# Eight modulation chunks move from the feed-forward stage to the attention heads of a fused transformer step

**Profile.** One profiled execution on the slowest core, in us unless ns is written; L12 is line 12 of the kernel. 1 busy time (PEld: TensorE's weight loads), 2 busy tenths in 40 slices (PEclk: granted clock), 3 DMA queues, 4 the chain that ended last, 5 costly groups with the idle time before them and its releaser, 6 DMA issues.

```text
span 1023.5 us, 10323 instructions; the slowest of 8 cores (1008.2 to 1023.5 us)
## 1 busy us (share of the span) xinstructions
PE 863.7 (84%) x3902; PEld 683.2 (67%) x3902; DVE 791.4 (77%) x969; ACT 493.7 (48%) x589; POOL 41.6 (4%) x64
## 2 busy tenths in 40 slices
PE   0197797799988978899797869999899999999995
PEld 0176676597866768766575647776677777766773
DVE  3777676768776888847698878888888887887886
ACT  0223223433344423222376436777577777766673
POOL 1000000031000110000000000003000000000001
PEclk9996787899998989979899778999899999999998
DMA  8999999999998998963589699998799999999992
GB/s 266 339 327 314 299 326 303 335 279 338 334 325 304 300 353 282 290 219 124 206 290 355 203 319 348 332 330 328 255 336 336 339 331 331 342 333 326 340 367 102
DMA packets 44482, 309.68 MB, mean 303 GB/s; under 512 B 5648, under 2 KB 5776, under 8 KB 7440
## 3 DMA queue, kind: packets, MB, share of 16 engines
q1 hardware_dynamic: 41616, 298.87, 86.8%
q0 software_dynamic: 2240, 10.00, 3.3%
q10 hardware_dynamic: 576, 0.15, 0.1%
HBM read 306.61 MB, written 2.39 MB: 302 GB/s over the span
## 4 chain that ended last, share of the span: by engine, by line
PE 39%; DMA 32%; DVE 20%; ACT 7%; issue 2%; SPq 0%; DVEq 0%; ACTq 0%
DMA raw<-in_wstream 32%; PE banks L935 10%; DVE wlo L709 9%; PE banks L937 9%; PE banks L936 9%; DVE acc L728 6%; ACT whi L535 4%; PE banks L1208 2%; PE banks L1119 1%; PE banks L1095 1%; PE banks L1094 1%; PE banks L1106 1%; ACT xg L572 1%; PE banks L1154 1%; PE banks L1093 1%
## 5 line engine op out<-in xcount | busy, mean ns | idle before, releaser
L535 ACT ACTIVATE whi<-raw 128x1024 fp32r<-128x1024 f32 x370 | 379.5, 1056 | 377.9 <-DMA raw<-in_wstream 318.9
L709 DVE TENSOR_TENSOR wlo<-raw,whi 128x1024 fp32r<-128x1024 f32 x370 | 446.1, 1242 | 114.1 <-ACT whi L535 109.1
L728 DVE SCALAR_TENSOR_TENSOR acc<-raw,conds,acc 128x512 f32<-128x512 f32 x348 | 238.0, 746 | 28.8 <-DMA raw<-in_wstream 28.4
L935 PE MATMUL banks<-whi,h2h 128*128 128x512 f32 x352 | 150.9, 429 | 22.4 <-DVE wlo L709 21.1
L937 PE MATMUL banks<-whi,h2l 128*128 128x512 f32 x352 | 144.0, 409 | 0.0
L936 PE MATMUL banks<-wlo,h2h 128*128 128x512 f32 x352 | 144.0, 409 | 0.0
L935 PE MATMUL banks<-whi,hx 128*128 128x512 f32 x176 | 77.3, 439 | 34.2 <-DVE hx L820 20.5
L935 PEld LDWEIGHTS banks<-whi,h2h 128*128 128x128 f32 x352 | 69.3, 197 | 45.9 <-DVE wlo L709 26.8
L936 PEld LDWEIGHTS banks<-wlo,h2h 128*128 128x128 f32 x352 | 69.6, 198 | 18.1 <-issue 2.4
L937 PEld LDWEIGHTS banks<-whi,h2l 128*128 128x128 f32 x352 | 69.3, 197 | 17.1
L935 PE MATMUL banks<-whi,fh 128*128 128x512 f32 x176 | 71.9, 408 | 7.6 <-DVE wlo L709 7.2
(11 more groups left out here) (188 smaller groups left out, 1049.9 us busy)
## 6 DMA issues: line engine op xcount, KB each, us to landing
raw<-in_wstream SPq DMA_DIRECT2D x284, 1024.0 KB, 8.8
xg<-in_xkeys POOLq DMA_DIRECT2D x4, 1024.0 KB, 13.0
rpbr<-in_rpb POOLq DMA_DIRECT2D x8, 144.0 KB, 8.2
xs<-in_xown POOLq DMA_DIRECT2D x1, 1024.0 KB, 6.8
out_y<-xs SPq DMA_DIRECT2D x4, 256.0 KB, 2.2
ropek<-in_rope_keys POOLq DMA_DIRECT2D x1, 512.0 KB, 13.0
V<-in_vc POOLq DMA_DIRECT2D x1, 512.0 KB, 18.5
KTt<-in_kcT POOLq DMA_DIRECT2D x1, 512.0 KB, 8.9
```

Of the source, the lines that this page charges most:

```text
L535: A(whi[:, m % HALVES, :], raw[:, n % SLOTS, x * 1024:(x + 1) * 1024], ACT.Copy).then_inc(hi_ready, 1)
L709: W.tensor_tensor(wlo[:, m % HALVES, :], raw[:, n % SLOTS, x * 1024:(x + 1) * 1024], whi[:, m % HALVES, :].bitcast(f32), ALU.subtract).the ...
L728: ins = W.scalar_tensor_tensor(out=a, in0=w, scalar=c, in1=a, op0=ALU.mult, op1=ALU.add)
L935: mm(out, ah, bh, start=first, stop=False)
```

**Timings so far.**

| what | value |
|---|---|
| time, median of 3 (lowest to highest) | 1024.72 us (1016.52 to 1028.22) |
| span of the profiled execution, slowest core | 1023.5 us |
| spans of the 8 cores | 1008.2 to 1023.5 us |
| TensorE matmul busy | 863.7 us (84%) |
| VectorE busy | 791.4 us (77%) |
| ScalarE busy | 493.7 us (48%) |
| weight stream, 284 issues from SyncE | 8.8 us from issue to landing (median) |
| read from HBM | 306.61 MB, 302 GB/s over the span |
| chain that ended last | PE 39%, DMA 32%, DVE 20%, ACT 7% |

**Computes.**

```python
m = silu(cond) @ w_mod + b_mod                      # 2048 -> 6 x 2048, one vector for all tokens
shift1, scale1, gate1, shift2, scale2, gate2 = split(m, 6)
z = (x * (1 + scale1) + shift1) @ w_in
o = concat(neighbourhood_attention(z), latent_attention(z))   # 8 + 8 heads
x = layernorm(alpha * x + gate1 * (o @ w_o), ln1_g, ln1_b)
h = x * (1 + scale2) + shift2
gate, up = split(h @ w_gu)                          # 2048 -> 2 x 5632
y = layernorm(alpha * x + gate2 * ((silu(gate) * up) @ w_down), ln2_g, ln2_b)
```

**Patch.** The eight chunks of the last group no longer stand between the w_gu chunks. All twelve groups are now spread over the steps ahead of the output projection, and the account gives a step of a latent head the weight 5.0 in place of 2.6 (and 2.6 in place of 1.6 for the last three steps, which only finish heads). The fold and modcol of the last group stand behind the first w_o chunk, where those of the group before it stood; two waits name the last group accordingly.

```diff
-LATE_GROUP = NGROUPS - 1
...
     if s[0] == "attend":
-        return 2.4 if s[1] < NH else 2.6 if s[1] < 2 * NH else 1.6
+        return 2.4 if s[1] < NH else 5.0 if s[1] < 2 * NH else 2.6
...
-    spread = len(mods) - 8
+    spread = len(mods)
     pe = 4.0
     ratio = CHUNK * (spread + sum(s[0] in ("w", "raw") for s in rest)) / (pe + sum(pe_work(s) for s in rest))
...
-        while dma + CHUNK <= pe * ratio and len(mods) > 8:
+        while dma + CHUNK <= pe * ratio and mods:
             take(1)
             dma += CHUNK
             if sums:
                 S.append(sums.pop())
-    take(len(mods) - 8)
+    take(len(mods))
...
         if n == 0:
-            S += [("fold", LATE_GROUP - 1), ("modcol", LATE_GROUP - 1), ("rowmm", 0, 0), ("rowmm", 0, 1)]
+            S += [("fold", NGROUPS - 1), ("modcol", NGROUPS - 1), ("rowmm", 0, 0), ("rowmm", 0, 1)]
...
-    for n in range(8):
-        after.setdefault(n + 1, []).append(("mod",) + mods[n])
-    after.setdefault(10, []).append(("fold", LATE_GROUP))
-    after.setdefault(12, []).append(("modcol", LATE_GROUP))
...
-                        pe.wait_ge(modcol_ready, LATE_GROUP)
+                        pe.wait_ge(modcol_ready, NGROUPS)
```

**Forecast.** Prediction: DMA transfers bound the stretch behind the first layer norm, and VectorE becomes the limit of the later latent heads. 1024.7 - 24 + 10 = about 1010 us, between 998 and 1021 us.

**Outcome.** The kernel now needs 0.89% less time.

The changed kernel takes 1013.39 us (median of 20 runs) against 1026.66 us before (20 runs, the same chip): a ratio of 0.9911, 95% interval 0.9886 to 0.9937, so about 9 us less. The profiled execution after is the shortest of its 20, 1007.52 us; its stages are therefore compared one by one, and not by its span.

The account below looks back on a forecast made before the run.

Parts of the forecast that it names:

- What the chunks cost where they left: Behind the first layer norm, DMA 97% busy: eight full transfers, 26 us, less perhaps 2; about 24 us go.
- Where they arrive: Up to the latent heads nearly the same pace holds; the eight chunks land there, roughly one more for each head.
- VectorE becomes the limit there: Latent heads, 464.5 to 490 us: four more chunks want 11.9 us, VectorE is idle 7.0, so heads stretch about 5 us.
- What that costs: Latent heads up to the output projection: 5 us, 2 us and 3 us, added to about 10 us more.
- 5 us for the later ones: Four latent heads from 464.5 to 490 us: four more chunks on VectorE stretch them by about 5 us.
- 2 us for the earlier ones: From 435 to 460 us: VectorE's 13 us idle nearly takes the other four chunks; 2 us allowed.
- the later folds and the longer queue: Up to the output projection: 3 us allowed for later folds and a longer queue on VectorE.
- The way to a slower kernel: All heads: TensorE waits for VectorE, clock 0.70 or below, heads about 10 us, not 6.4; some 20 us more, near 1030.

**Why the prediction was right on the time and wrong on what the heads pay.**

**The cause.** The kernel became 0.9% faster because eight 1 MB transfers left a place where every transfer delayed the products, and it kept only about a third of that, because the attention heads and the way up to the layer norm became 18 us longer. From the first layer norm to the first SiLU the kernel took 58.5 us before and 33.1 us after, 25.4 us less. With VectorE's steps for these chunks cut to 16 columns and the chunks left where they were, this stretch still took 56.2 us: the transfers set it. With the schedule's weights of the latent heads put back to 2.6 and 1.6, which spreads the same chunks otherwise ahead of the output projection, it was 32.6 us: the place of arrival does not matter for it.

**The time: in the range, helped by the width of the range.** The forecast was 1010 us, 14 us less, between 998 and 1021; 1013.39 us was measured. By the stages the move took away 25.4 us and brought 18.0, where the prediction had 24 and 10, and a range of 11 to 12 us to each side has room for a miss of 8. The ratio of 0.9911 is faster by under 1%, which had a chance of 0.27, and not faster by over 1%, which had 0.64.

**What the chunks cost where they left: right.** The prediction took eight transfers at 322 GB/s, 26 us less 2; the trace gave 25.4 us. The Trainium skill, page "DMA: Bandwidth & Descriptors", section "Specifications", gives a limit of about 358 GB/s from HBM for a core. By it the eight chunks would be worth 23.4 us, an estimate from the page; the trace shows 340 GB/s from 600 to 640 us in core 2 of both kernels, at a DMA share of 0.99 before and 1.00 after, a little below it.

**Where they arrive: right, in the latent heads.** In both kernels 78 modulation chunks stand ahead of the first latent head; from there to the output projection it is 10 before and 18 after. The prediction also said that VectorE becomes the limit there. With the last fold in the heads put behind them, the last three intervals between the starts of heads are 7.5, 7.9 and 7.4 us, against 6.4 us before, and in each TensorE waits 1.1 to 1.7 us for VectorE; that is this limit, 1.0 to 1.5 us for each head, near the 5 us that the prediction had for four. Core 1 of that kernel, the turned products of three heads on TensorE:

```profile
463.99 1.35 PE L1116 MATMUL banks<-PTL,Vm 128*128 128x128 f32 x10 [1.24 <-DVE olL L751]
471.94 1.35 PE L1116 MATMUL banks<-PTL,Vm 128*128 128x128 f32 x10 [1.67 <-DVE olL L751]
479.35 1.35 PE L1116 MATMUL banks<-PTL,Vm 128*128 128x128 f32 x10 [1.13 <-DVE olL L751]
```

**What that costs: wrong, 10 us forecast, 18 us measured.** The step that failed is the pricing of the heads: 5 us for the later ones, 2 us for the earlier ones, and 3 us for "the later folds and the longer queue". The heads took 13.7 us more and the way to the layer norm 4.3 us more. The fold, the sum of `acc` over the partitions on TensorE, was priced as a short piece of work, inside those 3 us. The kernel before shows a higher price: in its core 2 the head that holds a fold takes 8.0 us and the next one 10.8, where later heads take 6.4. Moving the last group forward draws the fold of the group before it in among the heads, and behind that fold the clock falls. Core 6 after, TensorE, scores left out:

```profile
463.20 1.35 PE L1114 MATMUL banks<-PTL,Vm 128*128 128x128 f32 x10 [1.24 <-DVE olL L749]
468.10 1.38 PE L1101 MATMUL banks<-diag,prL 128*128 128x128 f32 x10
471.14 1.35 PE L1114 MATMUL banks<-PTL,Vm 128*128 128x128 f32 x10 [1.67 <-DVE olL L749]
473.70 3.31 PE L1149 MATMUL banks<-ones,acc 128*128 128x1 f32 x16 [1.20 <-DVE acc L723]
483.52 2.50 PE L1101 MATMUL banks<-diag,prL 128*128 128x128 f32 x10
```

TensorE waits 1.24 and 1.67 us for VectorE in two heads and keeps its clock (1.38 us for ten products at 468.10). Then it waits 1.20 us at the fold, the fold itself takes 3.31 us in place of about 1.8, and the ten products that took 1.38 us take 2.50: the clock is at 1.2 GHz, half of 2.4. The interval around the fold is 12.5 us and the next one 11.0, against 6.4 us each before. Of the 13.7 us, 11.8 stand in the last three intervals between heads: 30.9 us (median of the cores) against 19.1 before. With this fold put behind the last head they took 22.9 us and the stretch of the heads fell from 65.2 to 57.1 us, while waits of 1.1 to 1.7 us for VectorE stayed. So 8 of the 13.7 us go with the fold among the heads and the clock that falls behind it.

This does not mean that VectorE has no part in these 8 us. With the fold left in its place and VectorE's steps for the chunks of both groups in the heads cut to 16 columns, the three intervals took 23.5 us. So the fold alone costs about 4.4 us there, VectorE's accumulation alone about 3.8, and some 3.6 us come only where both meet: where TensorE waits at the fold for a late VectorE, and the fold itself and the head around it are then slow too.

The way from the heads to the layer norm is VectorE's accumulation. With its steps cut for the last group alone, this way fell from 78.5 to 72.9 us, below the 74.2 of before, and the ratio to 0.9835. With the steps of both groups in the heads cut, heads and way together took 132.8 us in place of 143.7, and the ratio was 0.9768; this also takes away work that the kernel before had there. What remains above the 125.7 us of before is about 7 us: 4.4 at the last fold in the heads, as above, and about 2 in the first four intervals, where the earlier fold comes one head sooner (32.5 us against 30.6, in the changed kernel as in this one). No run took the earlier fold out, so these 2 us are read from the intervals and not shown by an edit.

**The way to a slower kernel: half true.** The prediction feared that TensorE, waiting for VectorE between heads, falls to the granted clock of 0.70 or below through all heads, plus 20 us. In core 6 the clock was 0.73 from 464.5 to 490 us (0.98 before), but 0.80 from 435 to 460 us (0.70 before). It fell behind the fold, and not behind the waits of 1.24 and 1.67 us shown above.

**The account's weights.** The prediction used the doubled weight to say where the chunks land, which held. It did not ask what the weight is worth. With the weights of before and all else of the change the kernel took 0.9891 of the time before, and with the new ones 0.9911, with intervals that overlap: the gain belongs to the move out of the feed-forward stage.

**What to carry to other kernels.**

A transfer is worth moving out of a stretch whose DMA share is near 1.00 (0.97 here), and the gain can be read ahead from bytes and rate: 24 us forecast, 25.4 us found. What it costs in the new place is not only the idle time of the engine that works on it: list every step that moves along with it, here a sum over partitions that stands in TensorE's order, and ask what the other engines do while it waits. A step that only has to be done some time should stand where nobody queues behind it, on either engine: put behind the heads, the fold gave 8.1 us back there, but VectorE, which next adds the bias to its sums, then stood 5.84 us for it in core 1, and the way to the layer norm grew by 5.1 us.

**What was not expected of the hardware.**

The clock of TensorE fell behind a fold even where TensorE hardly stood idle by the records. Core 2 of the kernel before, first a window (start and end, its length, busy us and instructions of TensorE, its weight loads, VectorE, ScalarE and GpSimd, then the granted clock, the DMA share and GB/s), then TensorE's timeline:

```profile
447.00:473.00 26.00, 25.75 (x113) 16.88 (x113) 13.95 (x32) 5.79 (x13) 0.00 (x0) 0.80 0.35 130
```
```profile
447.75 1.35 PE L1119 MATMUL banks<-PTL,Vm 128*128 128x128 f32 x10
448.94 1.84 PE L1154 MATMUL banks<-ones,acc 128*128 128x1 f32 x16
450.71 0.51 PE L1093 MATMUL banks<-mrowr,onesr 1*128 1x320 f32 x1
451.15 1.44 PE L1094 MATMUL banks<-knA,qnT 128*128 128x320 f32 x2
```

TensorE was busy in 25.75 of 26 us, and the mean granted clock was 0.80: behind sixteen products with one column the two products that take 0.81 us at the full clock took 1.44 us. The Trainium skill, page "TensorE: Matmul & The Clock Gate", section "What's actually happening", says that the throttled state is the default and activity releases it. Here the clock fell with TensorE busy by the records in 25.75 of 26 us, so the busy records of a trace alone do not tell at which of its two levels TensorE ran.

Nor does every such fold bring the clock down. With the schedule's weights of the latent heads as before and all else of the change, a fold stood among the heads without a wait on every core, and took 1.84 us on most. On four cores the next head took 6.4 us, as at the full clock (core 0: a granted clock of 1.00 from 452 to 466 us, around a fold at 462.95 us); on core 2 it took 9.3 us (0.76 in the same window, a fold at 453.99 us). What decides it on a core stays open. Core 0, then core 2 of that kernel, the fold and the ten products of the head behind it:

```profile
462.95 1.84 PE L1149 MATMUL banks<-ones,acc 128*128 128x1 f32 x16
...
468.34 1.38 PE L1101 MATMUL banks<-diag,prL 128*128 128x128 f32 x10
```
```profile
453.99 1.84 PE L1149 MATMUL banks<-ones,acc 128*128 128x1 f32 x16
...
460.59 2.50 PE L1101 MATMUL banks<-diag,prL 128*128 128x128 f32 x10
```

Waits of 1.1 to 1.7 us for VectorE in each of the last three heads, on the other hand, left the clock at full on seven of eight cores when the last fold stood behind the heads.
